# Reordering one recurrent tile against the next: natural matrices beside the state products, preparation in smaller pieces, output centring behind the next masks

### What does this kernel compute?

```python
def step(state, inp):
    r_t, w_t, k_t, v_t, kk_t, a_t = inp
    sa = einsum('bhij,bhj->bhi', state, -kk_t)
    state = (state * w_t[:, :, None, :] + sa[..., None] * (kk_t * a_t)[:, :, None, :]
             + v_t[..., None] * k_t[:, :, None, :])
    return state, einsum('bhij,bhj->bhi', state, r_t)

mu = mean(y, axis=-1, keepdims=True)
var = mean(square(y - mu), axis=-1, keepdims=True)
y = (y - mu) * rsqrt(var + GN_EPS) * gn_g + gn_b
bonus = sum(r_h * k_h * r_k, axis=-1, keepdims=True) * v_h
out = (y + bonus) * g
```

### What does the change do?

On DVE the five natural operations of tile t+1 are issued before the z additions of tile t, not at the start of tile t+1, and ACT computes the decays of tile t+1 after level 5 and not after C. On DVE the subtraction of the mean (reduce, scale, subtract) of tile t is issued after the masks and the first `tt` of tile t+1, the variance after the AK masks; ACT squares and POOL takes the roots accordingly later. The long piece of the next tile's preparation on DVE is cut in two (level 3 and level 4), and the pieces behind it move to after level 5 and after the next attention turn. PE prepares V, the spread of the key norms and the gate after level 5 and not at levels 4 and 5, and the bonus after w. One attention turn on PE moves to between the two state products.

```diff
@@ -900,12 +900,14 @@
                     pool.wait_ge(*at("kk_var", t))
                     power(s_kk[:, 8:16], s_kk[:, 0:8], 8, "kk_rs", t)
 
+                def output_roots(t):
+                    pool.wait_ge(*at("y_var", t))
+                    power(s_gn[:, 16:24], s_gn[:, 8:16], 8, "y_rs", t)
+
                 prepare(0)
                 for t in range(NT + 1):
-                    if t:
-                        pool.wait_ge(*at("y_var", t - 1))
-                        power(s_gn[:, 16:24], s_gn[:, 8:16], 8, "y_rs", t - 1)
                     if t == NT:
+                        output_roots(t - 1)
                         break
                     pool.wait_ge(*at("decays", t))
                     if t:
@@ -917,6 +919,8 @@
                     T0 = TT[:, :, 1, :, :]
                     step(pool.tensor_tensor(T0, AA, m_first[:, :].unsqueeze(1).unsqueeze(1).to_broadcast([P, 2, NPAIR, CHUNK]), ALU.mult))
                     link(pool, pool.tensor_tensor(T0, T0, spread, ALU.add), "t_first", t)
+                    if t:
+                        output_roots(t - 1)
                     if t + 1 < NT:
                         prepare(t + 1)
 
@@ -992,6 +996,10 @@
                         act.wait_ge(*at("rwkv_stored", t - 1))
                     link(act, act.activation(mixT[:, 0:4, :], g4(psum["T0"]), ACT.Copy), "mix_rwkv", t)
 
+                def square(t):
+                    act.wait_ge(*at("y_centred", t))
+                    link(act, act.activation(ysq, yc, ACT.Square), "y_sq", t)
+
                 act.wait_ge(*at("edge_one", 0))
                 for _ in prepare(0):
                     pass
@@ -1001,6 +1009,8 @@
                     ahead = prepare(t + 1) if t + 1 < NT else iter(())
 
                     next(turns, None)
+                    if t:
+                        square(t - 1)
                     next(turns, None)
                     for l in range(1, LEVELS):
                         next(turns, None)
@@ -1016,10 +1026,14 @@
                         elif l == 3:
                             act.wait_ge(*at("k_turned", t))
                             link(act, act.activation(Krows.rearrange("p q g j -> p (q g j)"), psum["T0"], ACT.Copy), "k_rows", t)
-                        if l in (1, 2, 4, 5):
+                        if l in (1, 2):
                             next(ahead, None)
                         if l == 4 and t:
                             mix_out(t - 1)
+                        if l == 5 and t + 1 < NT:
+                            decays(t + 1)
+                            next(ahead)
+                            next(ahead)
                     for g in range(2):
                         act.wait_ge(*at("w_done", t, g))
                         link(act, act.activation(W[:, :, :, g, :].rearrange("p w q i -> p q w i"),
@@ -1032,12 +1046,9 @@
                     for c_ in range(2):
                         link(act, act.activation(Cs[:, c_], by_q(f"T{c_}", CHUNK), ACT.Copy), "c", t, c_)
                     next(turns, None)
-                    if t + 1 < NT:
-                        decays(t + 1)
-                    act.wait_ge(*at("y_centred", t))
-                    link(act, act.activation(ysq, yc, ACT.Square), "y_sq", t)
                     next(turns, None)
                     next(turns, None)
+                square(NT - 1)
                 mix_out(NT - 1)
 
             @block.vector
@@ -1084,7 +1095,7 @@
                     link(dve, dve.tensor_tensor_scan(cum, scan_reset[:, :], sgd, 0.0, ALU.mult, ALU.add), "cum", t)
                     dve.wait_ge(*at("aaa_tanh", t, NPAIR - 1))
                     step(dve.tensor_scalar(av, av, 0.5, 0.5, ALU.mult, ALU.add))
-
+                    yield
                     step(dve.scalar_tensor_tensor(out=g4(kmod), in0=g4(av), scalar=-1.0, in1=over(c_ka, P), op0=ALU.add, op1=ALU.mult))
                     step(dve.scalar_tensor_tensor(out=g4(kmod), in0=g4(kmod), scalar=1.0, in1=pm_both[:, t % 2, 4:8, :], op0=ALU.add, op1=ALU.mult))
                     dve.wait_ge(*at("kk_rs", t))
@@ -1105,9 +1117,9 @@
                     link(dve, dve.tensor_scalar(s_gn[:, 8:16], s_gn[:, 0:8], 1.0 / HEAD, GN_EPS, ALU.mult, ALU.add), "y_var", t)
                     yield
                     link(dve, dve.tensor_tensor(g8(yb), V[:, t % 2].rearrange("p q g i -> p (q g) i"), over(s_bon[t % 2], HEAD), ALU.mult), "bonus_out", t)
+                    yield
                     dve.wait_ge(*at("y_rs", t))
                     step(dve.tensor_tensor(g8(yc), g8(yc), over(s_gn[:, 16:24], HEAD), ALU.mult))
-                    yield
                     step(dve.tensor_tensor(yc, yc, r_gng[:, :], ALU.mult))
                     step(dve.tensor_tensor(yc, yc, r_gnb[:, :], ALU.add))
                     yield
@@ -1119,18 +1131,26 @@
                 for _ in prepare(0):
                     pass
                 by8 = lambda ap: ap.rearrange("p a (c i) -> p (a c) i", c=2)
-                two_masks = m_pair[:, :, :].unsqueeze(1).to_broadcast([P, NPAIR, 2, CHUNK])
-                for t in range(NT):
-                    turns = attention(t)
-                    ahead = prepare(t + 1) if t + 1 < NT else iter(())
-                    tail = finish(t - 1) if t else iter(())
+
+                def natural(t):
                     dve.wait_ge(*at("decays", t))
                     step(dve.scalar_tensor_tensor(out=by8(natA), in0=by8(g4(kkr)), scalar=-1.0, in1=dx[:, :, 0:CHUNK], op0=ALU.mult, op1=ALU.mult))
                     step(dve.tensor_tensor(by8(natR), by8(pm_both[:, t % 2, 0:4, :]), dx[:, :, 1:], ALU.mult))
                     step(dve.tensor_tensor(kkr, kkr, av, ALU.mult))
                     link(dve, dve.tensor_tensor(natB, g4(kkr), g4(invE), ALU.mult), "nat_b", t)
                     link(dve, dve.tensor_tensor(natK, g4(kmod), g4(invE), ALU.mult), "nat_k", t)
-                    next(tail, None)
+
+                def centre(t):
+                    step(dve.tensor_reduce(s_gn[:, 0:8], g8(yb), AX_X, ALU.add))
+                    step(dve.tensor_scalar(s_gn[:, 0:8], s_gn[:, 0:8], 1.0 / HEAD, None, ALU.mult))
+                    link(dve, dve.tensor_tensor(g8(yc), g8(yb), over(s_gn[:, 0:8], HEAD), ALU.subtract), "y_centred", t)
+
+                natural(0)
+                two_masks = m_pair[:, :, :].unsqueeze(1).to_broadcast([P, NPAIR, 2, CHUNK])
+                for t in range(NT):
+                    turns = attention(t)
+                    ahead = prepare(t + 1) if t + 1 < NT else iter(())
+                    tail = finish(t - 1) if t else iter(())
                     for g in range(2):
                         dve.wait_ge(*at("ab_done", t))
                         link(dve, dve.tensor_tensor(AbB[:, g, :, 0:2, :], psum[f"T{g}"].rearrange("p (q a t) -> p q a t", q=NPAIR, a=2), two_masks, ALU.mult), "ab", t, g)
@@ -1142,11 +1162,14 @@
                     Tt0 = TT[:, :, 0, :, :]
                     step(dve.tensor_tensor(Tt0, AbB[:, :, :, 0, :], m_lvl[:, 0, :].unsqueeze(1).unsqueeze(1).to_broadcast([P, 2, NPAIR, CHUNK]), ALU.mult))
                     link(dve, dve.tensor_tensor(Tt0, Tt0, ident64[:, :].unsqueeze(1).unsqueeze(1).to_broadcast([P, 2, NPAIR, CHUNK]), ALU.add), "tt", t, 0)
+                    if t:
+                        centre(t - 1)
                     next(turns, None)
                     for g in range(2):
                         dve.wait_ge(*at("ak_done", t))
                         link(dve, dve.tensor_tensor(AkT[:, g], psum[f"T{g}"].rearrange("p (q a t) -> p q a t", q=NPAIR, a=2), two_masks, ALU.mult), "ak", t, g)
                     next(turns, None)
+                    next(tail, None)
                     whole = dx[:, :, CHUNK:CHUNK + 1].to_broadcast([P, NH, CHUNK])
                     for l in range(1, LEVELS):
                         for g in range(2):
@@ -1170,7 +1193,9 @@
                             next(tail, None)
                         if l in (2, 3, 4):
                             next(ahead, None)
+                    next(ahead, None)
                     next(turns, None)
+                    next(ahead, None)
                     for c_ in range(2):
                         dve.wait_ge(*at("gm_done", t))
                         src = psum[f"X{c_}"].rearrange("p (q h i) -> p q h i", q=NPAIR, h=2)
@@ -1178,6 +1203,8 @@
                         link(dve, dve.tensor_tensor(MT[:, c_], src[:, :, 1, :], decI[:, c_], ALU.add), "m", t, c_)
                         link(dve, dve.tensor_tensor(GT[:, :, part(c_)], src[:, :, 0, :], natR[:, :, part(c_)], ALU.add), "gt", t, c_)
                     next(turns, None)
+                    if t + 1 < NT:
+                        natural(t + 1)
                     for c_ in range(2):
                         dve.wait_ge(*at("c", t, c_))
                         dve.wait_ge(*at("z_done", t, c_))
@@ -1187,9 +1214,7 @@
                         dve.wait_ge(*at("y_done", t))
                         dve.wait_ge(*at("y0_rows", t))
```

(21 more changed lines are left out.)

### What did one profiled run look like?

One profiled execution on the slowest core, in us unless ns is written; L12 is line 12 of the kernel. 1 busy time (PEld: TensorE's weight loads), 2 busy tenths in 40 slices (PEclk: granted clock), 3 DMA queues, 4 the chain that ended last, 5 costly groups with the idle time before them and its releaser, 6 DMA issues. The chain is left out here.

```text
span 1996.7 us, 40655 instructions
## 1 busy us (share of the span) xinstructions
PE 1606.4 (80%) x16134; PEld 1064.4 (53%) x16135; DVE 869.5 (44%) x1904; ACT 605.6 (30%) x1169; POOL 397.8 (20%) x825
## 2 busy tenths in 40 slices
PE   3899999967778788878886996487889996999920
PEld 2744444336656567666663454354556664666610
DVE  2257686346666766766642122221212221222228
ACT  3213886712423334434430222011111111111112
POOL 7331457601110110110100000111111111111123
PEclk8899999978889999999997996698989998999965
DMA  9493534320021010010003645399999999999755
GB/s 308 165 381 128 189 119 156 114 79 26 13 67 58 13 36 26 13 36 7 7 7 102 246 169 200 110 358 372 375 364 343 329 341 343 357 338 335 240 197 187
DMA packets 195983, 362.07 MB, mean 181 GB/s; under 512 B 29984, under 2 KB 67920, under 8 KB 195856
## 3 DMA queue, kind: packets, MB, share of 16 engines
q1 hardware_dynamic: 158128, 305.98, 44.4%
q0 software_dynamic: 37728, 54.34, 8.8%
HBM read 303.48 MB, written 56.64 MB: 180 GB/s over the span
## 5 line engine op out<-in xcount | busy, mean ns | idle before, releaser
L1837 PE MATMUL psX<-arena 128*64 128x256 f32 x1536 | 192.3, 408 | 49.8 <-DMA arena<-in_e_down_dram 48.2
L1837 PEld LDWEIGHTS psX<-arena 128*64 128x64 f32 x1536 | 121.6, 148 | 134.0 <-issue 89.8
L1861 PE MATMUL psP<-arena 128*64 128x512 f32 x768 | 175.4, 599 | 0.0
L1799 DVE SCALAR_TENSOR_TENSOR arena<-arena,psX 128x256 f32<-128x256 f32 x48 | 20.2, 422 | 347.3 <-ACT arena L1770 341.5
L792 PE MATMUL psP<-arena 128*128 128x512 f32 x320 | 142.8, 601 | 2.9 <-DVE arena L693 2.9
L792 PE MATMUL psX<-arena 128*128 128x512 f32 x320 | 142.6, 601 | 1.9 <-DVE arena L693 1.9
L487 ACT ACTIVATE arena<-arena 128x1024 bf16<-128x1024 f32 (+5 forms) x138 | 134.2, 973 | 32.5 <-POOL arena L444 28.6
L1774 ACT ACTIVATE arena<-psP 128x512 f32<-128x512 f32 x48 | 28.7, 597 | 378.9 <-PE psP L1861 378.9
L1748 POOL DMA_DIRECT2D expert_rows<-arena x48 | 41.7, 869 | 497.0 <-ACT arena L1774 468.1
L889 POOL TENSOR_TENSOR st<-st,mhalf 128x8 f32<-128x8 f32 x16 | 27.2, 1698 | 535.1 <-DVE st L1105 418.4
L1642 PE MATMUL psP<-arena 128*128 128x512 f32 x256 | 115.9, 612 | 15.8 <-DMA arena<-mix_T 10.7
(11 more groups left out here) (399 smaller groups left out, 2770.8 us busy)
## 6 DMA issues: line engine op xcount, KB each, us to landing
arena<-in_e_gate_dram SPq DMA_DIRECT2D x32, 2048.0 KB, 10.0
arena<-in_e_up_dram SPq DMA_DIRECT2D x32, 2048.0 KB, 24.7
arena<-in_e_down_dram SPq DMA_DIRECT2D x32, 2048.0 KB, 23.6
arena<-in_ada_w_dram SPq DMA_DIRECT2D x12, 2048.0 KB, 15.1
expert_rows<-Z POOLq DMA_DIRECT2D x34, 512.0 KB, 17.5
expert_rows<-arena POOLq DMA_DIRECT2D x48, 256.0 KB
proj_T<-arena SPq DMA_DIRECT2D x36, 256.0 KB, 2.0
arena<-in_x_dram SPq DMA_DIRECT2D x16, 512.0 KB, 7.1
```

The lines of the kernel that those rows point to most:

```text
L1799: dve.scalar_tensor_tensor(out=hid, in0=hid, scalar=1.0, in1=psum["X0"][:, 0:DE // 2], op0=ALU.add, op1=ALU.mult).then_inc(q("half_gated"), 1)
L1837: mm = pe.matmul(psum["X0"][BLK * h:BLK * h + BLK, 0:DE // 2], xT[:, k, :], gate_w[u][:, k, DE // 2 * h:DE // 2 * (h + 1)], start=(k == 0) ...
L1861: mm = pe.matmul(psum["P0"][BLK * half:BLK * half + BLK, :], hidT[:, f, h, :], down_w[u][:, KE // 2 * h + f, D // 2 * half:D // 2 * (half ...
```

### How fast was the old version?

| quantity | us |
|---|---|
| median of three runs (lowest, highest) | 1998.74 (1995.21, 2001.17) |
| the profiled execution, its own time | 1998.57 |
| its span in the trace | 1996.7 |
| first start of the natural matrices (L1128), tile 0 / tile 7 | 450.4 / 972.5 |
| stretch 581 to 657 (76 us): PE busy / DVE busy / ACT busy | 57.98 / 50.84 / 26.42 |
| stretch 889 to 972 (83 us): PE busy / DVE busy / ACT busy | 69.36 / 53.58 / 33.45 |
| DVE idle before the state sum z (L1184), 16 times | 45.6 |
| one DVE operation on 128x512 f32 (L1128 to L1132) | 0.69 |

### What happened to the run time?

New time over old: 0.9869, so faster.

The changed kernel took 1973.51 us (median of four runs, 1972.75 to 1977.93) against 1999.95 us before; the ratio is 0.9869, 95% interval 0.9847 to 0.9890. That is 26 us less. The span of the profiled execution fell from 1996.7 to 1971.1 us, and busy time hardly moved: PE 1606.1 us (1606.4 before), DVE 871.0 (869.5), ACT 605.5 (605.6), POOL 399.5 (397.8). So over the whole kernel the gain is idle time taken out; the matrix engine's busy time did not fall.

The account below looks back on a forecast made before the run. In the mix stage PE, the busiest engine, was taken to stand idle behind a late DVE, mostly at level 4 (36.2 us). Sum: 24 + 6 - 2 = 28 us less, 1971 us, range 1959 to 1986 us.

Parts of the forecast that it names:

- Taking five DVE operations out of the piece ahead of the level-4 masks: Level 4, seven tiles preparing a next one: 3.36 us moved behind level 4 shortens PE's wait, 24 us in all.
- The product behind the shorter wait keeps the faster rate: PE's 64 matmuls at level 4: 3.68 us against 2.03 at level 1; about 1 us per tile returns, 5 to 7 us.
- PE's own preparation pieces only move and count as nothing: PE's preparation of the next tile: its pieces only change place, counted as nothing.
- The tile boundary returns up to 12 us, costs 14 us, and so loses 2 us: Between tiles: up to 12 of 14.0 us waiting behind ACT returns; centring and variance cost 14 us; booked 2 us lost.
- The centring costs because DVE is what PE waits for behind the masks: Between masks and the attention's first maximum: 1.6 us of centring, with variance about 2 us per tile, 14 us.
- The rival, that the work moved behind level 4 finds no idle time: PE waits as long at level 5, boundary returns nothing: 18 us more, 2016 us; slower was given 0.05.

### Why was the prediction right, and which of its terms were not?

The forecast was 1971 us; 1973.5 us was measured. **The main cause of the gain is the split of the next tile's preparation**: DVE's long piece ahead of the level-4 masks is cut in two, and PE's pieces that depend on its second half move with it. With this part alone the kernel took 1967.8 us, 31.0 us less than before (ratio 0.9851); with all the rest but this part, 2001.2 us (ratio 1.0009, interval on both sides of 1). The forecast booked 30 us for this part and a loss of 2 us for the rest.

- *Taking five DVE operations out of the piece ahead of the level-4 masks shortens PE's wait there by 3.4 us in each of seven tiles, 24 us.* Right. PE's wait ahead of its level-4 product fell from 35.8 to 12.3 us over the seven tiles, and in tile 2 from 5.65 to 2.28 us, where about 2 us had been expected to remain. Over the whole stage PE's waits for the masked matrices fell from 36.2 to 14.1 us, 22.1 us.
- *The product behind the shorter wait keeps the faster rate, which returns 5 to 7 us.* Right for the product: its 64 matmuls took 24.9 us over the seven tiles before and 17.9 us after, 7.0 us less. In tile 2 they went from 3.68 to 2.08 us, with the granted clock at 1.00 where it had been 0.50. But it was luck in part which tiles gained: the product still took 3.51, 3.31 and 2.75 us in tiles 0, 1 and 3. And not all of it stayed a gain. From the fourth X (the first product of level 4) to the first z (the first state product), PE's way became 26.5 us shorter; less the 22.1 us of wait, about 4 us are left for the clock and all else. PE's busy time over the whole kernel is the same as before (1606.1 and 1606.4 us).
- *PE's own preparation pieces only move and count as nothing.* Right for the sum: 44.8 us less from the X of level 4 to the X of level 5, 12.2 us more up to w, 6.1 us more up to the first z. But the sentence hid that the move is needed. With DVE's piece cut and PE's pieces left at level 4 the kernel took 2014.0 us, 15 us more than before. PE waited 18.0 us for DVE's norms in a new place, and in tile 2 ran at a granted clock of 0.56 for 4.2 us behind that wait. Over the stage its idle time fell by 10.0 us, and its busy time rose by 23.9 us.
- *The tile boundary returns up to 12 us, costs 14 us, and so loses 2 us.* The net was close by luck: both terms were too small, and the errors nearly cancel. Over tiles 0 to 6 the way from the first z to the next AB (the first product of a tile) became 16.9 us shorter, since both ACT's hold on the attention output and DVE's work ahead of AB went. Behind AB, 11.6 us were lost up to the X of level 1 and 5.1 us up to level 4. The runs give the same sizes: with the centring put back directly behind y the whole change took 1952.1 us, 15.7 us less than the split preparation alone, and with the centring behind the masks 21.4 us more than that. The last tile, which I did not look at, has no next AB to gain for: there the centring costs another 2.7 us (12.6 us from AB to X, 9.9 before), and the attention's product of probabilities and values, now between the two z, puts off the end of y by 3.4 us. So the boundary part shows a small loss in the traces (y of the last tile ends at 1027.3 us with the full change and at 1024.1 us with the split alone); the times of these two kernels, 1973.5 and 1967.8 us, ratios 0.9869 and 0.9851, have overlapping intervals and don't settle it.
- *The centring costs because DVE is what PE waits for behind the masks, about 2 us per tile.* Right as to the wait, which grew from 9.4 to 22.6 us, and short of the whole cost. With the centring put back directly behind y, where DVE has 2.08 us of idle time while PE makes AB, and everything else as in the change, the kernel took 1952.1 us (ratio 0.9766). PE's wait for the masked logits fell from 22.6 to 8.3 us, and the matmuls behind it ran at a granted clock of 1.00 in tile 3, where with the centring behind the masks it was 0.60. The term left out is this clock: over the stage PE was busy 477.6 us and not 486.1 us. Behind the masks the centring also ran longer, 1.84 us and not 1.6 us, since its small scaling took 0.40 us beside POOL.
- *The rival, that the work moved behind level 4 finds no idle time and the time ends near 2016 us.* It did not happen in the change. The time came near it, 2014.0 us, with DVE's cut alone, but by another way: PE waited for the norms at level 4, and not for the masks at level 5.

Where the two clocks are concerned, the Trainium skill, "TensorE: Matmul & The Clock Gate", Part 1: The HAM clock gate, gives 1.2 and 2.4 GHz as idle and busy rate of the matrix engine. In these traces 64 matmuls took 3.68 us at a granted clock of 0.50 and 2.08 us at 1.00, and 32 matmuls 1.97 and 1.15 us, so halving the clock made them 1.7 to 1.8 times as long.

What stays open: how the 16.9 us ahead of AB divide between the natural matrices, the decays and the attention turn, which no run moved one by one; how the 5.1 us between the X of level 1 and the X of level 4 divide between the variance, the later roots on POOL and the clock; whether moving PE's pieces without cutting DVE's would gain anything, which was not run; and why the first AB of the stage starts 2.3 us earlier (451.8 against 454.1 us).

### What carries over to other kernels?

When two engines run in program order and one waits at a fixed place, look for the long piece of unrelated work just ahead of that place on the other engine, cut it, and move with it everything that consumes its second half; here the cut with them gained 31 us, and the cut without them moved 18.0 us of the wait to a new place and cost 15 us. Put work that is not urgent where the engine has to wait for a product anyway (here behind y, while AB is made), not behind the first urgent use of that product. Where the clock row shows that the granted clock falls behind an idle stretch of PE, count the slower work behind it too: here 3.15 us of wait were followed by two groups of matmuls that took 1.4 us more than at full clock, and 5.65 us of wait by a product that took 1.6 us more.

### What did the runs show of the hardware that was not expected?

- The granted clock fell behind gaps that are short in this kernel's terms. With DVE's piece cut and PE's left in place, a wait of 2.58 us (PE busy 1.10 us of the 3.69 us up to its end) was followed by 4.2 us at 0.56, while the 2.28 us wait in the changed kernel was followed by 1.00. With the split preparation alone, a wait of 2.29 us at the same place of the same tile was followed by 3.53 us at 0.54. Idle time of the same length can cost clock or not; these runs don't show what decides it.
- Some DVE operations were slower beside POOL. The probabilities' scaling (128x512) took 1.12 us in the changed kernel at 659.60 us, while POOL ran L899, and 0.48 us at 656.12 us with POOL idle; the other operations of this shape and line, all with POOL idle, took 0.49 us at most. The tiny mean scaling (128x8, L1145) took 0.40 us beside POOL in seven tiles and 0.17 us in the eighth, with POOL idle. Both ended within 0.3 us of the POOL operation beside them. The reduce ahead of the mean scaling (L1144) was not slower: it took 0.69 us beside POOL, as in the kernel before. The Trainium skill, "Trainium Architecture — The Big Picture", "What this means for kernel authors", says that VectorE and GpSimd share a pair of SBUF ports under an exclusive lock; the two slower rows agree with that, and the reduce does not show it. So POOL work that moves can slow DVE where it lands. Timeline of the kernel after, DVE and then POOL:

```profile
656.12 0.48 DVE L1079 TENSOR_SCALAR arena<-arena,st 128x512 f32<-128x512 f32 x1
...
659.60 1.12 DVE L1079 TENSOR_SCALAR arena<-arena,st 128x512 f32<-128x512 f32 x1
```

```profile
649.55 1.59 POOL L921 TENSOR_TENSOR arena<-arena,ident 128x512 f32<-128x512 f32 x1
657.68 1.64 POOL L889 TENSOR_TENSOR st<-st,mhalf 128x8 f32<-128x8 f32 x1 [6.54 <-DVE st L1117]
659.40 1.04 POOL L899 TENSOR_TENSOR arena<-arena,cols 128x512 f32<-128x512 f32 x1
```
